# A new order of the steps on all five engines in a fused gated-linear-attention and short-convolution layer

## The edit

The lists of all five engines are written in a new order, with new PSUM banks to fit. The steps are the same, and so are the order of the weight loads and what each step computes. One step changes otherwise: the square of the last tile writes its unused output to another buffer and waits for another event. The diff, cut to the stretches that matter (TensorE's list unless marked):

```diff
@@ stage 0 @@
             gate_tile(1, 2)
             low_tile(3)
+            key(0, 0, at=1)
+            key(0, 1, at=5)
+            gate_logits(0, 0, at=4)
+            gate_logits(0, 1, at=6)
+            query(0, 0, at=0)
+            gate(0, 2, at=3)
+            query(0, 1, at=4)
+            gate(0, 3, at=6)
+            conv(0, 0, 1, at=1)
+            conv(0, 0, 2, at=0)
+            conv(0, 0, 0, at=5)
+            score(0, 0, at=3)
+            val(0, 1, 0, 2, at=4)
             gate_tile(0, 3)
+            val(0, 2, 0, 2, at=5)
...
             gate_tile(1, 3)
-            gate_logits(0, 0, at=2)
-            gate_logits(0, 1, at=5)
-            query(0, 0, at=4)
-            key(0, 0, at=6)
-            gate(0, 2, at=0)
-            gate(0, 3, at=3)
-            conv(0, 0, 0, at=2)
...
@@ stage 1 @@
-            gate(1, 2, at=0)
-            gate(1, 0, at=4)
-            out(0, 1, 1, at=6)
-            gate(1, 1, at=3)
-            out(0, 1, 0, at=7)
+            gate(1, 2, at=2)
+            low(1, at=4)
+            out(0, 0, 0, at=3)
+            gate_logits(1, 1, at=6)
+            gla(0, 3, at=7)
+            key(1, 0, at=4)
+            val(1, 2, at=1)
+            conv(1, 0, 0, at=5)
+            gate_logits(1, 0, at=3)
+            gate(1, 0, at=6)
+            out(0, 2, 1, at=0)
+            out(0, 1, 0, at=1)
+            out(0, 0, 1, at=3)
+            d_conv("u", at=0)
...
@@ stage 2 @@
+            low(2, at=2)
+            norm_sum(1, 0, at=6)
+            key(2, 0, at=0)
+            gate_logits(2, 0, at=3)
+            update(1, 1, at=2)
+            gate_logits(2, 1, at=1)
+            conv(2, 1, 1, at=6)
+            norm_sum(1, 1, at=3)
             d_val(at=1)
...
+            d_update(1, 0, at=0)
+            d_update(1, 1, at=1)
+            d_read(0, at=2)
...
@@ the end @@
+            out(3, 2, 1, at=4)
+            out(3, 1, 1, at=2)
+            out(3, 1, 0, at=0)
+            d_conv_out(at=6)
+            carry_transpose(at=5)
+            out_quarter(0, at=3)
+            out_quarter(1, at=1)
+            out_quarter(3, at=4)
             out_quarter(2, at=2)
-            out_quarter(3, at=1)
@@ ScalarE, last_square @@
-                q.wait_ge(act_norm, "rstd", "out", 3, 2)
+                q.wait_ge(hT_in[3], 3)
                 q.wait_ge(dve_out, "resq", k)
-                e.activation(out=junk[:, cols], in_=X[RES[3][3]][:, cols], func=AF.Square, accum_out=acc[:, k:k + 1]).then_inc(
+                e.activation(out=XS[0][:, cols], in_=X[RES[3][3]][:, cols], func=AF.Square, accum_out=acc[:, k:k + 1]).then_inc(
```

More of the change, by code:

```diff
@@ new lines, in tensor_program @@
+            key_transpose(at=6)
+            conv(0, 1, 1, at=1)
+            conv(0, 1, 3, at=2)
+            update(0, 0, at=7)
+            conv(0, 0, 3, at=4)
+            gla(0, 0, at=6)
+            conv(0, 2, 1, at=1)
+            norm_sum(0, 0, at=0)
+            score(0, 1, at=7)
+            conv(0, 2, 2, at=3)
+            conv(0, 2, 0, at=4)
+            conv(0, 1, 2, at=0)
+            val(0, 2, 6, 8)
+            gla(0, 1, at=7)
+            conv(0, 2, 3, at=6)
+            x_transpose(1, 0, at=4)
@@ new lines, in tensor_program @@
+            conv(0, 3, 0, at=1)
+            conv(0, 3, 1, at=3)
+            conv(0, 3, 2, at=4)
+            val(1, 0, at=0)
+            x_transpose(1, 1, at=1)
+            conv(0, 3, 3, at=6)
+            val(1, 1, at=3)
+            norm_sum(0, 1, at=2)
+            x_transpose(1, 3, at=0)
+            gla(0, 2, at=1)
+            update(0, 1, at=5)
+            x_transpose(1, 2, at=4)
+            score(0, 3, at=3)
+            norm_sum(0, 2, at=2)
+            val(1, 3, at=0)
+            gate(1, 2, at=2)
@@ new lines, in tensor_program @@
+            gate(1, 1, at=5)
+            out(0, 1, 1, at=1)
+            out(0, 3, 1, at=0)
+            gate(1, 3, at=4)
+            out(0, 3, 0, at=7)
+            conv(1, 1, 0, at=2)
+            d_key(at=6)
+            d_low(at=3)
+            conv(1, 3, 1, at=1)
+            d_conv("c", at=5)
+            d_gate_logits(at=0)
+            conv(1, 0, 2, at=7)
+            conv(1, 1, 3, at=4)
+            out(0, 2, 0, at=3)
+            conv(1, 0, 1, at=5)
+            conv(1, 3, 0, at=0)
@@ new lines, in tensor_program @@
+            query(1, 0, at=7)
+            key(1, 1, at=6)
+            conv(1, 0, 3, at=3)
+            conv(1, 1, 2, at=5)
+            score(1, 0, at=6)
+            conv(1, 2, 2, at=2)
+            score(1, 1, at=7)
+            conv(1, 3, 2, at=6)
+            conv(1, 1, 1, at=7)
+            conv(1, 2, 1, at=5)
+            val(2, 1, at=2)
+            gla(1, 0, at=7)
+            update(1, 0, at=3)
+            conv(1, 2, 0, at=6)
+            val(2, 0, at=0)
+            score(1, 2, at=1)
@@ new lines, in tensor_program @@
+            score(1, 3, at=6)
+            gla(1, 1, at=4)
+            d_conv("z", at=3)
+            conv(1, 3, 3, at=5)
+            d_query(at=0)
+            conv(1, 2, 3, at=1)
+            low(2, at=2)
[6 more added lines that the diff above has]
+            norm_sum(1, 1, at=3)
+            d_val(at=1)
+            out(1, 0, 1, at=7)
@@ new lines, in tensor_program @@
+            gate(2, 1, at=5)
+            gla(1, 2, at=2)
+            gla(1, 3, at=3)
+            out(1, 0, 0, at=1)
+            norm_sum(1, 3, at=7)
+            out(1, 1, 1, at=0)
+            conv(2, 0, 0, at=4)
+            d_key_transpose(at=1)
+            out(1, 1, 0, at=7)
+            norm_sum(1, 2, at=0)
+            conv(2, 1, 2, at=3)
+            gate(2, 3, at=4)
+            gate(2, 2, at=1)
+            d_conv("b", at=7)
+            conv(2, 2, 0, at=0)
+            val(2, 3, at=2)
@@ new lines, in tensor_program @@
+            query(2, 0, at=5)
+            conv(2, 1, 0, at=7)
+            conv(2, 0, 2, at=1)
+            conv(2, 0, 1, at=2)
+            query(2, 1, at=5)
+            out(1, 2, 1, at=3)
+            out(1, 3, 0, at=2)
+            d_update(0, 0, at=0)
+            out(1, 2, 0, at=5)
+            out(1, 3, 1, at=3)
+            d_update(0, 1, at=1)
+            key(2, 1, at=2)
+            gate(2, 0, at=5)
+            conv(2, 1, 3, at=3)
+            d_update(1, 0, at=0)
+            d_update(1, 1, at=1)
@@ new lines, in tensor_program @@
+            d_read(0, at=2)
+            conv(2, 2, 1, at=7)
+            conv(2, 0, 3, at=6)
+            score(2, 1, at=5)
+            conv(2, 3, 2, at=7)
+            conv(2, 3, 0, at=0)
+            d_read(1)
+            update(2, 0, at=1)
+            conv(2, 2, 2, at=4)
+            d_score(at=5)
+            val(2, 2, at=6)
+            val(3, 1, at=3)
+            score(2, 0, at=0)
+            conv(2, 2, 3, at=7)
+            gla(2, 0, at=1)
+            d_update(2, 1, at=5)
+            val(3, 0, at=6)
@@ L736, in tensor_program @@
+            d_read(2)
+            conv(2, 3, 1, at=0)
+            d_update(2, 0, at=4)
+            score(2, 3, at=7)
+            gla(2, 1, at=6)
             d_read(3)
+            conv(2, 3, 3, at=0)
             d_gla()
[L738 to L746, removed]
@@ L779, in tensor_program @@
[L779 to L785, removed]
+            d_update(3, 1, at=4)
+            norm_sum(2, 1, at=5)
+            d_update(3, 0, at=7)
+            key(3, 0, at=3)
+            low(3, at=5)
+            d_norm_sum(at=4)
+            conv(3, 1, 1, at=7)
+            gate_logits(3, 0, at=5)
+            gate_logits(3, 1, at=0)
+            conv(3, 2, 0, at=4)
@@ L786, in tensor_program @@
+            conv(3, 0, 0, at=6)
+            norm_sum(2, 0, at=5)
+            conv(3, 0, 1, at=2)
+            score(2, 2, at=0)
+            out(2, 1, 1, at=5)
+            gla(2, 2, at=0)
+            conv(3, 1, 0, at=3)
+            norm_sum(2, 2, at=5)
+            conv(3, 1, 2, at=6)
+            update(2, 1, at=1)
+            d_out(at=2)
+            conv(3, 0, 2, at=5)
+            gla(2, 3, at=4)
             key(3, 1, at=0)
-            gate_logits(3, 1, at=1)
-            gate(3, 0, at=2)
@@ L789, in tensor_program @@
-            norm_sum(2, 2, at=3)
+            out(2, 0, 0, at=2)
             gate(3, 3, at=1)
[L791 to L802, removed]
-            conv(3, 3, 1, at=7)
@@ L804, in tensor_program @@
[L804 to L819, removed]
@@ new lines, in tensor_program @@
+            query(3, 1, at=7)
+            gate(3, 1, at=4)
+            gate(3, 2, at=2)
+            out(2, 1, 0, at=3)
+            conv(3, 0, 3, at=1)
+            conv(3, 2, 1, at=0)
+            score(3, 1, at=7)
+            val(3, 2, at=3)
+            out(2, 2, 1, at=2)
+            update(3, 0, at=4)
+            conv(3, 3, 2, at=0)
+            conv(3, 3, 0, at=7)
+            score(3, 0, at=3)
+            score(3, 2, at=6)
+            conv(3, 1, 3, at=2)
+            conv(3, 2, 2, at=5)
@@ new lines, in tensor_program @@
+            gla(3, 0, at=4)
+            conv(3, 3, 1, at=7)
+            conv(3, 2, 3, at=1)
```

(408 more changed lines are left out.)

866 lines of the change are left out of this document (235 added, 631 removed).

## What the kernel has to compute

```python
h = rmsnorm(x, norm_gain)                                  # D = 1024
q, k, v, g_gla, gk_lr, u, b_gate, c_gate, g_conv = split(h @ w_in)
# 4 heads, dk 64, dv 128: S_t = diag(a_t) S_{t-1} + k_t^T v_t, o_t = q_t S_t
gk = log_sigmoid(gk_lr @ w_gk_up + b_gk) / 16
o, S_new = gla(q * dk ** -0.5, k, v, gk, S0)
o = rmsnorm(o, gla_norm_gain) * silu(g_gla)
# short convolution, width 3, 512 channels
hc = c_gate * u
yc = b_gate * conv3(concat(conv0, hc), conv_w) * silu(g_conv)
y = rmsnorm(x + concat(o, yc) @ w_out, final_norm_gain)
# for the prompt (S0 = conv0 = 0) and for the decode tokens (S0, conv0 given);
# outputs: y of both, the new states of both
```

## Where the time went without the edit

| | before |
|---|---|
| time, median of 2 runs | 325.65 us (323.89 to 327.41) |
| time of the profiled execution | 326.3 us |
| its span, slowest core | 324.7 us (cores 319.5 to 324.7) |
| mean granted clock of the cores | 0.987 to 0.992 |
| TensorE busy | 299.6 us, 92% |
| VectorE busy | 217.3 us, 67% |
| ScalarE busy | 200.3 us, 62% |
| GpSimd busy | 84.4 us, 26% |
| bytes moved | 42.93 MB, mean 132 GB/s |

### Profiler output for the unedited kernel

The page is one execution under the profiler, slowest core; times in us unless marked ns, Lnnn a source line. Parts: engine busy times, 40 slices in busy tenths (PEclk is TensorE's granted clock), DMA queues, the critical chain, the costliest instruction groups (busy, mean ns, idle before and its releaser), DMA issues.

```text
span 324.7 us, 6230 instructions; the slowest of 8 cores (319.5 to 324.7 us)
## 1 busy us (share of the span) xinstructions
PE 299.6 (92%) x1902; PEld 147.9 (46%) x1935; DVE 217.3 (67%) x313; ACT 200.3 (62%) x431; POOL 84.4 (26%) x127
## 2 busy tenths in 40 slices
PE   7489999999969999998899999999989999999991
PEld 2264454555424665544344444454434444444451
DVE  5636363689355588974836878686887755788684
ACT  3646726975574767764765645677748574645655
POOL 2994011243200002652243702121041000313200
PEclk9999999999989999999999999999999999999998
DMA  7999999999343076596305387896430150030114
GB/s 156 210 164 162 164 167 261 201 174 200 137 99 130 2 227 164 142 167 155 100 2 129 81 180 203 204 242 162 97 99 17 47 213 14 5 129 0 20 65 195
DMA packets 33632, 42.93 MB, mean 132 GB/s; under 512 B 14456, under 2 KB 23296, under 8 KB 33344
## 3 DMA queue, kind: packets, MB, share of 16 engines
q1 hardware_dynamic: 28128, 30.42, 34.4%
q0 software_dynamic: 5184, 11.77, 21.2%
q10 hardware_dynamic: 288, 0.35, 0.4%
HBM read 38.10 MB, written 10.95 MB: 151 GB/s over the span
## 4 chain that ended last, share of the span: by engine, by line
PE 57%; DMA 23%; DVE 7%; issue 6%; ACT 3%; POOL 2%; SPq 1%; DVEq 0%; ACTq 0%; POOLq 0%
PE ps L311 34%; PE ps L420 12%; DMA X<-x_all 8%; DMA w_in_bf<-w_in_l 5%; PE ps L346 4%; DMA hT<-xs 3%; DMA X<-gla_in 3%; PE ps L442 2%; DMA kz<-kT 2%; DMA gla_s<-X 2%; DVE X L1675 1%; POOL w_in_bf L2139 1%; DVE fb L1644 1%; DVE X L1766 1%; DMA y<-X 1%
## 5 line engine op out<-in xcount | busy, mean ns | idle before, releaser
L311 PE MATMUL ps<-hT,w_in_bf 128*128 128x512 bf16 x730 | 169.5, 379 | 5.3 <-DMA hT<-xs 1.8
L311 PEld LDWEIGHTS ps<-hT,w_in_bf 128*128 128x128 bf16 x752 | 71.6, 98 | 86.8 <-issue 7.0
L858 ACT ACTIVATE junk<-X 128x1024 bf16<-128x1024 f32 x30 | 31.6, 1052 | 27.7 <-DMA X<-x_all 14.1
L1668 DVE TENSOR_TENSOR X<-ps,X 128x512 f32<-128x512 f32 x30 | 20.6, 689 | 20.8 <-PE ps L420 20.4
L2186 POOL TENSOR_TENSOR fb<-fb,fs 128x512 f32<-128x512 f32 x16 | 22.0, 1376 | 38.2 <-DVE fb L1644 35.1
L420 PE MATMUL ps<-w_out_bf,mixG 128*128 128x512 bf16 x117 | 31.4, 388 | 0.2
L420 PE MATMUL ps<-w_out_bf,mixC 128*128 128x512 bf16 x118 | 31.4, 388 | 0.1
L944 ACT ACTIVATE fs<-ps 128x512 f32<-128x512 f32 x32 | 18.9, 594 | 20.4 <-PE ps L311 17.8
L346 PE MATMUL ps<-w_v_bf,hT 128*128 128x512 bf16 x126 | 30.3, 379 | 0.1
L1644 DVE SCALAR_TENSOR_TENSOR fb<-hp,idp_sb,fb 128x512 f32<-128x512 f32 x32 | 27.1, 847 | 2.5 <-ACT fb L1010 1.0
L2181 POOL COPY carry<-hp 128x2 f32<-128x2 f32 x16 | 5.0, 310 | 74.2 <-DVE hp L1631 74.2
(11 more groups left out here) (175 smaller groups left out, 415.2 us busy)
## 6 DMA issues: line engine op xcount, KB each, us to landing
X<-x_all SPq DMA_DIRECT2D x25, 512.0 KB, 5.1
y<-X SPq DMA_DIRECT2D x15, 512.0 KB, 2.8
w_in_bf<-w_in_l POOLq DMA_DIRECT2D x24, 256.0 KB, 23.7
w_out_bf<-w_out_l POOLq DMA_DIRECT2D x2, 1024.0 KB, 52.3
X<-gla_in SPq DMA_DIRECT2D x8, 256.0 KB, 6.7
gla_s<-X SPq DMA_DIRECT2D x8, 256.0 KB, 3.7
w_v_bf<-w_v_l POOLq DMA_DIRECT2D x4, 256.0 KB, 23.5
X<-x_all POOLq DMA_DIRECT2D x2, 512.0 KB, 36.2
```

Source lines behind the costliest of these rows:

```text
L311: ins = e.matmul(out=b[:], lhsT=w_in[:, c, kc, :], rhs=HT[i % 2][:, kc, :], start=(kc == 0), stop=(kc == KC - 1))
L858: e.activation(out=junk[:], in_=src[:], func=AF.Square, accum_out=st[:, n, 0:1]).then_inc(act_norm.sem, act_norm.step("sum", *name))
L1668: e.tensor_tensor(out=xb[:, cols], in0=ps("out", i, t, hf)[:], in1=xb[:, cols], op=ALU.add).then_inc(dve_out.sem, dve_out.step("res", i, t ...
```

## On the chip

The kernel now needs 2.8% less time.

The kernel takes 316.02 us (median of 11 runs, 315.08 to 316.70), against 324.77 us before (10 runs on the same chip, 323.88 to 327.41). The ratio is 0.9722, 95% interval 0.9699 to 0.9746: 2.8% faster, 8.75 us. The forecast was 322.0 us.

A forecast was written before the change was run, and what follows sets the result against it. The prediction took TensorE to bound the kernel, with only idle time and clock to win. Gains of 7.1 us at best less 3.6 us given back left 3.5 us net, from 325.65 to 322.0 us, range 315.5 to 329.0.

The forecast's parts named there:

- TensorE bounds the kernel: Whole kernel: the same matmuls after the change, TensorE busy 299.59 of 325 us, so only idle time and clock can be won.
- Nothing from the tail: Behind the last matmul: about 7.4 us idle in the last 25 us, from which no gain was expected.
- Nothing from the start: Before the first tiles and weights arrive: about 8 us idle, expected to stay because the order of loads is unchanged.
- The wait of 2.6 us for the decode tile: Stretch 80 to 100 us: the decode value projection waits for its transposed tile; the 2.6 us should go.
- the 1.8 us of clock behind it: Stretch 80 to 100 us: mean granted clock of 0.91, up to 1.8 us more to win.
- The wait of 1.0 us for the decode state: The read of the decode state waits 1.0 us; it moves later with its copy, so this should go.
- the 3.4 us of waits for weights and tiles: Early weight waits of 1.6 us and later stages' transposed-tile waits of 1.8 us; more room may take half.
- 7.1 us at best: Sum of the gains in the middle: 2.6 + 1.8 + 1.0 + half of 3.4 us.
- I count 3.6 us given back: New waits of the remade order, with steps crowding into the third stage: 3.6 us lost, leaving 3.5 us net.

## Afterwards

### Why the forecast had the side right and the size wrong

The main cause of the outcome: the new order took nearly all stops of TensorE behind its start away at once, from 6.7 to 1.0 us in the mean of the eight cores, and with the longest of them a fall of its clock worth 1.5 us. Together that is 7.2 of the 9.5 us by which the mean span of the cores fell in the two profiled executions (the measured times fell by 8.75 us). The start gave 0.9 us more. That such a stop costs about what it lasts, and more when the clock falls, is shown on the chip: in the kernel after, a stop of 3.2 us that was put in cost 4.4 to 4.7 us (316.02 to 320.68 us), one of 1.24 us cost 0.6 to 0.8 us.

Point by point:

- TensorE bounds the kernel, and only its idle time and clock can be won: right. Its busy time moved by 1.2 us (299.6 to 298.4 us), the span by 11.1 us.
- Nothing from the tail: right, 6.7 and 6.6 us from the last matmul to the end. Nothing from the start: 0.9 us off, most of it at the waits for weights between 20 and 80 us; no run took the start by itself.
- The wait of 2.6 us for the decode tile and the 1.8 us of clock behind it go: right. Neither is in the profile after, and on seven of eight cores the clock's loss there had been 1.7 us. With the decode value product alone moved in the kernel before, both went too.
- The wait of 1.0 us for the decode state goes: right. Of the 3.4 us of waits for weights and tiles half was to go: on the slowest cores they fell from 3.4 to 1.7 us, right as well.
- "7.1 us at best" is a term that was sized too small. It counted four rows only, and the list before had smaller ones that I left out (0.8, 0.6, 0.6, 0.5 and three of 0.3 us, 3.4 us in all), which went too.
- "I count 3.6 us given back": new waits that the new order was to bring. This is the step that failed most. Only 0.7 us came back, at a norm sum of the decode part that waited on all eight cores and on none before; the slowest core has 0.6 us more for a tile. The number came from no row. It was a guess that a new order brings waits of its own.

That guess was not foolish, and the runs show where it holds. In the kernel before, with its decode value product moved by hand, the stop of 2.6 us and the clock's fall were gone, and only 1.9 of 4.3 us were won; with three more moves nothing more (324.9 us against 325.0 for the kernel before), and with the chain of one load moved earlier nothing more either (325.0 us against 326.5 on its chip, again 0.6% less). On cores of each, TensorE came earlier to a step whose load or copy came no earlier, or stopped at a place where it had not before. The traces show this for a part of the loss only; the rest stays open. The remade order changes all five lists together. The clearest piece is a tile load that ScalarE reads. It went out at 142.0 us and held ScalarE for 3.3 us; now it goes out at 131.6 us and holds nobody. Put back by 6 us in the kernel after, that one entry cost about 2.3 us (1.1 to 3.4 us), part of it through a fall of the clock on three cores. Which of the other moves carry how much was not tried, so the gain is shown as the sum of the stops and not move by move.

The Trainium skill says in "TensorE: Matmul & The Clock Gate", section "What's actually happening", that the throttled clock is the default and that activity releases it. The traces agree: the clock fell behind stops of 2.6 and 3.2 us on seven of eight cores each (0.57 to 0.94 granted in stretches of 4 us), and came back by itself under matmuls. The length of one stop does not settle it. Behind a single stop of 1.24 us no core lost its clock. In the kernel after with one tile load issued later, one core lost it behind two stops of 0.9 and 1.24 us, 1.6 us apart. In the kernel before with four moves made by hand, stops of 2.6 to 2.7 us that ended at 155 to 158 us cost none of three cores its clock.

The row of the tile load named above gives 0.35 us in the kernel before, yet its reader started 8.8 us after its issue (142.04 to 150.80 us). The Trainium skill says in "Perfetto Trace Analysis", section "DMA Instruction — HWDGE (DVE, Sync)", that the time of the data's movement is not in such a row; here the trace agrees, and the lead that a load needs is read from issue to landing (8.7 us for this load before; 4.2 to 5.5 us for the tile loads between 120 and 160 us in the kernel after, slowest core), not from the row.

### What to carry to other kernels

When an in-order engine bounds the kernel, add up all of its waits on every core, small ones too, and take that sum plus the clock's loss as what a better order can win; a price for new waits has to come from rows or be left to the range. Taking one wait out by hand may win less than the wait (here 1.9 of 4.3 us), so look at all cores for the waits that grow behind it, and follow these to their loads. Look for a load's first reader at the head of another engine's list before the load has landed: it blocks all that stands behind it.

### What the hardware did that I had not expected

- A stop of TensorE can cost more than it lasts: at one place 1.24 us cost at most itself and 3.2 us cost 4.4 to 4.7 us, as the clock was granted at 0.57 to 0.94 for the next 4 to 8 us on seven of eight cores. A fall cost about 1.7 us each time, whatever the stop before it: 3.2 us, 2.6 us, 1.7 us, or 0.9 and 1.24 us close together. Stops of 2.6 to 2.7 us elsewhere, on three cores, had no fall behind them, so the price cannot be read from the length of one stop.
- The spread of the times differed between orders of the same work: the kernel with four moves took 321.4 to 326.2 us, and the remade order stays within 315.1 to 316.7 us. Why was not tried.
- A block of 3.9 to 5.3 us on ScalarE became only 1.9 to 3.3 us on TensorE, at steps that read ScalarE's and VectorE's later results, not the blocked tile itself.
